# Norms of the past rows: from squares of row tiles on ScalarE to squares of the transposed tiles, added on GpSimd

## The chip, the cores and the metric

The kernel runs on the eight cores of one Trainium2 chip, each with its own TensorE (matmuls), VectorE (DVE), ScalarE (ACT), GpSimd (POOL), SyncE (SP, which here only issues transfers) and on-chip memories SBUF and PSUM. The cores do not talk to each other. The time of an execution is that of its slowest core, in device microseconds (us). The kernel before takes 254.67 us (median of three runs, 254.26 to 254.92).

## The reference, cut to what matters

One layer of a streaming encoder on 1024 tokens of 1024 features, float32. The front of it is what the change touches:

```python
h = rmsnorm(x)                       # x / sqrt(mean(x*x) + eps) * gain, per token
z = h @ W_in + b_in                  # split: attention q, k, v; mLSTM q, k, v, o; gates
mq, mk = silu(causal_dwconv(z's mLSTM q and k))
# attention over two chunks of 64; mLSTM: a state summed over all earlier tokens,
# weighted by exponential gates
x += concat(rmsnorm(att), rmsnorm(ml)) @ W_out
x += (silu(gate) * up) @ W_down      # gate, up: convolved h2 @ W_up
out = rmsnorm(x)
```

A core produces 128 tokens. For the mLSTM it also needs keys, gates and the weighted sum over the up to 894 tokens before its own; these are "the past".

## The kernel before, in words

Layout. The past comes in twice: as eight transposed tiles `xp` k = 0..7 (128 features on the partitions, 896 tokens along the row) and as seven row tiles `xt` (128 tokens on the partitions, 1024 features). The core's own 256 columns (its tokens and 128 before them) come as two tiles `xo`, four feature blocks each. The first key weights `wk` come in pieces of 256 columns, all later weights as blocks of 128 output columns (`w`, 512 KB each). All of them go through a ring of 15 SBUF slots. `LOADS` (L75) is the list of transfers in the order in which SP issues them; a transfer into a used slot waits until the slot's last reader is done (L383 to L391).

Past keys, for k = 0..7. ACT makes a rounded copy of the weights (`wk_hi`, L496) and of the tile times its gain (`xp_hi`, L503); DVE makes the remainders (`wk_lo`, L771, and `xp_lo`, L774), each from two operands in SBUF. TensorE multiplies hi by hi, hi by lo, lo by hi into four PSUM banks (L1187). After k = 3 and k = 7 it also computes the past gates from the raw tiles (L1195). None of this needs the norms: they are applied afterwards to the finished keys.

Norm of the own columns. ACT squares the `xo` tiles (L516), DVE adds the eight blocks (L797 to L799), TensorE sums over the partitions (L1200), ACT takes the root (L558, behind a table load), DVE inverts it (L803) and scales the eight blocks (L808). In between both engines go on with the hi and lo parts; the place of each of these steps in an engine's program is written by hand.

Norm of the past rows. ACT squares each row tile with a running sum along the row (L528, seven times), takes the root of the seven columns (L532), DVE inverts them (`rstd`, L820). TensorE turns the result into rows (L1217, `rstd_turned`), which ACT keeps and DVE multiplies onto the keys (L842).

Then TensorE multiplies the own columns with one weight block after another (`z_block`, L1150; the matmuls are L1147), first the two own key blocks MK and MK+1, and GpSimd only does small things: constants, a fold of convolution taps (`k_fold`, L440 to L446), masks (L463). The row tiles are needed again much later: ACT and DVE scale them by `rstd` (L510, L780) for the state matmuls (L1139 to L1141). Attention, output projection, up and down projection (L1482, L1491) follow.

An engine works its own list in order and waits at semaphores; `squares`, `x_squared`, `own_added` and so on in the code are such semaphores.

Of the kernel before, what the change touches and what calls it, by code (L numbers as in the profile page):

```python
# [5 lines left out]
ALU = mybir.AluOpType  # L6
# [53 lines left out]
for _name, _cols in (("g1", NK), ("b_in", ZT), ("g2", NK), ("g_att", 4), ("g_ml", ML_HEADS),  # L60
# [14 lines left out]
LOADS = [("xp", 0), ("w", 0), ("xp", 1), ("w", 1), ("xp", 2), ("xp", 3), ("xo", 0),  # L75
         ("xp", 4), ("xo", 1), ("xp", 5), ("xp", 6), ("xp", 7)]
LOADS += [("xt", i) for i in range(PT)]
LOADS += [("w", b) for b in range(MQ, UP)]

# [33 lines left out]
def hymba_kernel(nc, x_prior_t, x_own_t, x_rows, w_blocks, w_key, w_down, w_gate, vectors, rows4, ident_in, key_mask, v_bias,  # L113
                 final_g, x_res, out):
    with ExitStack() as ctx:
# [51 lines left out]
        xg = at(K_AT + 2 * (PR + 4) * 4, "xg", [NK, E])  # L167
        rstd_past = kc[:, 1, :]
        kp = at(K_AT, "kp", [PT, 2 * P])
        mt = at(K_AT + 2 * (PR + 4) * 4, "mt", [NK, 2 * P])  # L170
        junk = at(ROWS_AT, "junk", [D])
# [49 lines left out]
        ssq, root, rstd = sb("ssq", [P, PT]), sb("root", [P, PT]), sb("rstd", [P, PT])  # L221
# [29 lines left out]
        past_tops, past_shift = bank[5][0:ML_HEADS, 320:320 + P], bank[5][:, 480:480 + ML_HEADS]  # L251
        past_norms = (bank[7], bank[1])
# [19 lines left out]
        def half_of(h):  # L272
# [6 lines left out]
            log_room_made y_stored own_squared own_added own_summed own_rooted x_squared x_rooted x_rstd rstd_turned rstd_kept xo_made gates_done block_done z_made k_kept k_scaled k_folded k_conv k_made  # L279
# [93 lines left out]
        def _(sp):  # L373

            for n, (kind, k) in enumerate(LOADS):
# [19 lines left out]
                dst = raw[slot]  # L395
                if kind == "xp":
                    if k < 2:
                        c = past_part("head", k)
                        sp.dma_start(dst[:, c], x_prior_t[k][:, c]).then_inc(head_loaded[k], 16)
                    c = past_part(kind, k)  # L400
                    sp.dma_start(dst[:, c], x_prior_t[k][:, c]).then_inc(raw_loaded[slot], 16)  # L401
                    if k == 1:
                        sp.dma_start(gate_w[:, :, :], w_gate).then_inc(s["gate_w_loaded"], 16)
                    if k == 3:
# [11 lines left out]
        def _(pool):  # L416
# [57 lines left out]
        def _(act):  # L474
# [31 lines left out]
            def xt_high(i):  # L506

                act.wait_ge(s["gates_read"], NK)
                act.wait_ge(s["x_rstd"], 1)
                nc.scalar.activation(xt_hi[:, i, :], raw_of(("xt", i))[:, :], ACT.Copy, scale=rstd[:, i:i + 1])\  # L510
# [8 lines left out]
            squares = [0]  # L519

            def x_square(i):

                wait_raw(act, ("xt", i))
                src = raw_of(("xt", i))[:, :]
                if squares[0]:
                    act.wait_ge(s["x_squared"], squares[0])
                squares[0] += 1
                nc.scalar.activation(junk[:, :], src, ACT.Square, accum_out=ssq[:, i:i + 1]).then_inc(s["x_squared"], 1)  # L528

            def x_root():  # L530
                act.wait_ge(s["x_squared"], squares[0])
                nc.scalar.activation(root[:, :], ssq[:, :], ACT.Sqrt, bias=eps[:, :], scale=1.0 / D)\  # L532
                    .then_inc(s["x_rooted"], 1)
# [11 lines left out]

            high("wk", 2)
            high("xp", 2)
            high("wk", 3)
            high("xp", 3)
            act.wait_ge(s["mem_made"], 12)  # L550
            own_square(0)
            high("wk", 4)
            high("xp", 4)
            own_square(1)
            high("wk", 5)
            high("xp", 5)
            act.wait_ge(s["own_summed"], 1)
            nc.scalar.activation(own_root, bank[7][:, 0:W], ACT.Sqrt, bias=eps[:, :], scale=1.0 / D).then_inc(s["own_rooted"], 1)  # L558
            for item in SPLITS[14:]:
                high(*item)  # L560
# [14 lines left out]
            for i in range(PT):  # L575
                x_square(i)
            x_root()
# [180 lines left out]
        def _(dve):  # L758
# [35 lines left out]
            for item in SPLITS[6:12]:  # L794
                low(*item)
# [4 lines left out]
            for item in SPLITS[12:14]:  # L800
                low(*item)
            dve.wait_ge(s["own_rooted"], 1)
            after(nc.vector.reciprocal(own_root, own_root))  # L803
            for k in range(2):
                low("wk", 6 + k)
                low("xp", 6 + k)
# [327 lines left out]
        def _(pe):  # L1134
# [34 lines left out]
            for k in range(NK):  # L1169
# [28 lines left out]
                if k == 4:  # L1198
# [3 lines left out]
            pe.wait_ge(s["xo_made"], 2)  # L1202
            z_block(MK)
            z_block(MK + 1)
# [401 lines left out]
```

## Time and profile before

| what | value |
|---|---|
| profiled execution, slowest core | 254.71 us, of which 252.9 us from first to last instruction (core 2) |
| TensorE busy | 240.6 us, 95% of the span |
| VectorE, ScalarE, GpSimd busy | 157.5, 135.4 and 7.9 us |
| granted TensorE clock | 0.995 of full speed on core 2, no slice below 9 tenths until the last |
| transfers | 59.18 MB, 234 GB/s over the span |

The profile is of one execution. Its page lists the busy time of each engine, the span cut into 40 slices, the chain of work that ended last, and the costliest groups of instructions. A busy TensorE is not one at its peak, but it is one that waits for nothing. The spans of the eight cores lie between 251.4 and 252.9 us.

### The profile page before, as it was taken

The page shows a single profiled execution, that of the slowest core. Times are in us where ns is not written, and L with a number is a line of the kernel's source. Part 1 is how long each engine was busy: PE and PEld are TensorE (multiplying, and loading weights), DVE is VectorE, ACT ScalarE, POOL GpSimd, SP SyncE. Part 2 cuts the span into 40 slices and gives each one's busy share as a digit, 9 for nine tenths or more (in the row PEclk, how much of TensorE's full clock was granted, in tenths as well). Part 3 has the DMA queues.
Part 4 walks back from the last instruction along what each step waited for, and adds up shares of the span by engine and source line. Part 5 has one row for each costly group of instructions (what it writes and reads, how often), then busy time and mean ns, then how long its engine had stood idle before and what let it go on. Part 6 is the DMA issues. An engine that isn't in the chain of part 4 may idle for free.

```text
span 252.9 us, 4828 instructions; the slowest of 8 cores (251.4 to 252.9 us)
## 1 busy us (share of the span) xinstructions
PE 240.6 (95%) x1891; PEld 220.5 (87%) x1891; DVE 157.5 (62%) x363; ACT 135.4 (54%) x292; POOL 7.9 (3%) x35
## 2 busy tenths in 40 slices
PE   6896999999999899999999999999999999999991
PEld 6674769999998799899899999999999999999980
DVE  0546874969679994613443877776756666565652
ACT  4545976776798546213144554645444534544454
POOL 2030010000000020001000000000000000000000
PEclk9999999999999999999999999999999999999997
DMA  6999999989117741006999999999999999980002
GB/s 117 295 310 312 335 291 315 319 273 262 66 38 216 239 169 49 0 0 186 248 315 343 316 297 333 343 323 351 325 321 296 317 338 345 334 314 21 3 0 83
DMA packets 18254, 59.18 MB, mean 234 GB/s; under 512 B 2292, under 2 KB 3956, under 8 KB 18232
## 3 DMA queue, kind: packets, MB, share of 16 engines
q1 hardware_dynamic: 17432, 57.15, 70.9%
q0 software_dynamic: 368, 1.32, 1.9%
q10 hardware_dynamic: 432, 0.40, 0.5%
q8 instruction: 15, 0.25, 0.5%
q14 instruction: 7, 0.06, 0.1%
HBM read 58.34 MB, written 0.52 MB: 233 GB/s over the span
## 4 chain that ended last, share of the span: by engine, by line
PE 74%; DVE 8%; ACT 5%; DMA 5%; SPq 4%; issue 2%; DVEq 0%; ACTq 0%
PE ps L1482 31%; PE ps L1147 8%; PE ps L1491 7%; PE ps L1434 6%; DMA raw<-in_x_prior_t 5%; PE ps L1494 4%; PE ps L1139 2%; PE ps L1187 2%; PE ps L1140 2%; PE ps L1141 2%; PE ps L1421 1%; DVE kc L859 1%; DVE qk L869 1%; SPq L382 1%; SPq L401 1%
## 5 line engine op out<-in xcount | busy, mean ns | idle before, releaser
L1482 PEld LDWEIGHTS ps<-h,raw 128*128 128x128 f32 x480 | 55.9, 190 | 1.3
L1482 PE MATMUL ps<-h,raw 128*128 128x130 f32 x480 | 56.1, 274 | 0.0
L1147 PE MATMUL ps<-xo,raw 128*128 128x130 f32 (+2 forms) x288 | 37.5, 289 | 0.0
L1147 PEld LDWEIGHTS ps<-xo,raw 128*128 128x128 f32 x288 | 35.5, 191 | 1.3 <-issue 0.4
L1103 DVE TENSOR_TENSOR down_lo<-raw,down_hi 128x1024 fp32r<-128x1024 f32 x15 | 18.4, 1226 | 9.8 <-ACT down_hi L725 9.8
L1109 DVE SCALAR_TENSOR_TENSOR u_lift<-ps,vec,u_lift 128x128 f32<-128x128 f32 x42 | 14.7, 350 | 10.4 <-ACT u_lift L733 9.7
L733 ACT ACTIVATE u_lift<-ps,vec 128x128 f32<-128x128 f32 x21 | 9.6, 456 | 20.5 <-PE ps L1482 20.5
L1139 PE MATMUL ps<-kp_hi,xt_hi 128*128 128x256 f32 x56 | 16.6, 296 | 1.2 <-DVE kp_lo L989 0.6
L739 ACT ACTIVATE act_hi<-act_f 128x128 fp32r<-128x128 f32 x22 | 6.8, 310 | 20.2 <-DVE act_f L1117 20.2
L1482 PE MATMUL ps<-h,raw_rows 128*128 128x130 f32 x144 | 17.1, 275 | 0.0
L1482 PEld LDWEIGHTS ps<-h,raw_rows 128*128 128x128 f32 x144 | 16.7, 190 | 0.2
L1140 PE MATMUL ps<-kp_lo,xt_hi 128*128 128x256 f32 x56 | 15.8, 283 | 0.0
L1141 PE MATMUL ps<-kp_hi,xt_lo 128*128 128x256 f32 x56 | 15.8, 283 | 0.0
L725 ACT ACTIVATE down_hi<-raw 128x1024 fp32r<-128x1024 f32 x15 | 15.6, 1042 | 0.0
L1109 DVE SCALAR_TENSOR_TENSOR u_gate<-ps,vec,u_gate 128x128 f32<-128x128 f32 x42 | 14.6, 348 | 0.7
L1491 PE MATMUL ps<-down_hi,act_hi 128*128 128x512 f32 x42 | 14.8, 433 | 0.0
L774 DVE SCALAR_TENSOR_TENSOR xp_lo<-raw,vec,xp_hi 128x896 fp32r<-128x896 f32 (+2 forms) x10 | 9.6, 963 | 7.8 <-ACT xp_hi L503 7.8
L1494 PE MATMUL ps<-down_hi,act_lo 128*128 128x512 f32 x42 | 13.2, 395 | 0.0
L1491 PE MATMUL ps<-down_lo,act_hi 128*128 128x512 f32 x42 | 13.1, 394 | 0.0
L503 ACT ACTIVATE xp_hi<-raw,vec 128x896 fp32r<-128x896 f32 (+2 forms) x10 | 8.8, 892 | 7.8 <-DMA raw<-in_x_prior_t 7.7
L1139 PEld LDWEIGHTS ps<-kp_hi,xt_hi 128*128 128x128 f32 x56 | 10.7, 191 | 2.2 <-DVE kp_lo L989 2.0
L686 ACT ACTIVATE mt<-ps,vec 128x256 f32<-128x256 f32 x8 | 3.8, 475 | 16.5 <-PE ps L1141 16.5
(287 smaller groups left out, 434.0 us busy)
## 6 DMA issues: line engine op xcount, KB each, us to landing
raw<-in_w_blocks SPq DMA_DIRECT2D x54, 512.0 KB, 17.9
raw<-in_w_down SPq DMA_DIRECT2D x15, 512.0 KB, 19.5
raw_rows<-in_w_blocks SPq DMA_DIRECT2D x10, 512.0 KB, 19.3
raw<-in_x_rows SPq DMA_DIRECT2D x7, 512.0 KB, 15.8
raw_rows<-in_w_down SPq DMA_DIRECT2D x7, 512.0 KB, 19.3
raw<-in_x_prior_t SPq DMA_DIRECT2D x6, 448.0 KB, 11.9
raw_x<-in_w_blocks SPq DMA_DIRECT2D x4, 512.0 KB, 19.1
raw<-in_w_key SPq DMA_DIRECT2D x8, 128.0 KB, 8.3
```

What stands on the lines that cost most here:

```text
L725: nc.scalar.activation(down_hi[i % 3][:, :], raw_of(("down", i))[:, :], ACT.Copy).then_inc(s["down_hi_made"], 1)
L733: nc.scalar.activation(dst[i % 2][:, :], up_of(i, j)[:, 0:P], ACT.Identity, bias=column("b_ffn", c), scale=column("w_ffn", c * FFN_TAPS))\
L1103: nc.vector.tensor_tensor(down_lo[i % 3][:, :], raw_of(("down", i))[:, :], down_hi[i % 3][:, :].bitcast(F32), ALU.subtract).then_inc(s["do ...
L1109: ins = nc.vector.scalar_tensor_tensor(out=dst[i % 2][:, :], in0=up_of(i, n)[:, j:j + P], scalar=column("w_ffn", c * FFN_TAPS + j), in1=ds ...
L1139: mm(dst, a_hi, b_hi, start=first, stop=False, **how)
L1140: mm(dst, a_hi, b_lo, start=False, stop=False, **how)
L1141: return mm(dst, a_lo, b_hi, start=False, stop=last, **how)
L1147: ins = mm(dst, w_part(b, k), xo[:, k, first:], start=k == 0, stop=k == NK - 1)
L1434: ins = mm(bank[n % OUT_BANKS][:, 0:E], w_part(WOUT + n, k), mix, start=k == 0, stop=k == NK - 1)
L1482: ins = mm(up_bank(i, j)[:, 0:E], w_part(b, k), moving[:, k, :], start=k == 0, stop=k == NK - 1)
L1491: mm(bank[6 + n], a[:, :], w[:, n * HALF:(n + 1) * HALF], start=False, stop=False, skip_group_check=True)
L1494: ins = mm(bank[6 + n], a_lo[:, :], w_hi[:, n * HALF:(n + 1) * HALF], start=False, stop=i == FT - 1, skip_group_check=True)
```

## The change

Three things are done differently until the two own key blocks are through.

1. The past's squares. ACT squares each transposed tile after its hi part (`x_square(k)`, 896 columns): k = 0 straight into `square_sum`, the others in turn into two buffers `squares_of`. GpSimd adds each of these seven to `square_sum` (new loop, before `k_fold`), one after the other. Seven matmuls of one column each then sum over the partitions (`past_squares`), and ACT takes the root from PSUM. The seven squarings of row tiles and their running sums go. A buffer of squares is written again only after GpSimd has added it (`x_added`).
2. The transfers. `xp` 4 moves ahead of the first own tile and `xp` 5 ahead of the second; three small constants (110 KB) go behind `xp` 7; the row tiles are loaded in turns with the first weight blocks and no longer all ahead of them.
3. The own columns' norm. Its squares, additions, sum and root stand one place (the root two) later among the hi and lo parts, and the own key blocks are computed by halves, the first as soon as the first four feature blocks are scaled.

```diff
+for _i in range(PT):
+    LOADS += [("w", MQ + _i), ("xt", _i - 1)] if _i else [("w", MQ)]
...
+                        sp.wait_ge(s["x_squared"], m + 1)
...
+            for k in range(1, NK):
+                pool.wait_ge(s["x_squared"], k + 1)
+                if k > 1:
+                    pool.wait_ge(s["x_added"], k - 1)
+                nc.gpsimd.tensor_tensor(square_sum[:, :], square_sum[:, :], squares_of[:, k % 2, :], ALU.add)\
+                    .then_inc(s["x_added"], 1)
...
-                nc.scalar.activation(junk[:, :], src, ACT.Square, accum_out=ssq[:, i:i + 1]).then_inc(s["x_squared"], 1)
...
+            def x_square(k):
+
+                if k > 2:
+                    act.wait_ge(s["x_added"], k - 2)
+                dst = squares_of[:, k % 2, :] if k else square_sum[:, :]
+                nc.scalar.activation(dst, raw_of(("xp", k))[:, 0:PR], ACT.Square).then_inc(s["x_squared"], 1)
...
-                if k == 4:
+                if k == 6:
                     pe.wait_ge(s["own_added"], 1)
                     mm(bank[7][:, 0:W], ones[:, :], xo[:, 0, :], start=True, stop=True).then_inc(s["own_summed"], 1)
...
-            pe.wait_ge(s["xo_made"], 2)
-            z_block(MK)
-            z_block(MK + 1)
+            pe.wait_ge(s["own_rooted"], 1)
+            pe.wait_ge(s["x_added"], NK - 1)
+            for i in range(PT):
+                ins = mm(past_squares[:, i:i + 1], square_sum[:, i * P:(i + 1) * P], ones[:, 0:1], start=True, stop=True)
+            ins.then_inc(s["x_summed"], 1)
+            for n in range(2):
+                pe.wait_ge(s["xo_made"], n + 1)
+                for b in (MK, MK + 1):
+                    for k in range(4 * n, 4 * n + 4):
```

ScalarE before, from the first own tile to the row tiles' squares (`xo<-raw` is an own tile's square, `xo<-ps,eps` the own root, `junk,ssq` the row tiles' squares):

```order
L516 ACTIVATE xo<-raw 128x1024
L496 ACTIVATE wk_hi<-raw 128x256
L503 ACTIVATE xp_hi<-raw,vec 128x896
L516 ACTIVATE xo<-raw 128x1024
L496 ACTIVATE wk_hi<-raw 128x256
L503 ACTIVATE xp_hi<-raw,vec 128x896
L558 ACT_TABLE_LOAD
L558 ACTIVATE xo<-ps,eps 128x256
L496 ACTIVATE wk_hi<-raw 128x256
L503 ACTIVATE xp_hi<-raw,vec 128x896
L496 ACTIVATE wk_hi<-raw 128x256
L503 ACTIVATE xp_hi<-raw,vec 128x896
```

ScalarE now, from the second own tile (its square is L529; L537 is the square of a transposed tile, L571 the own root, L589 the root of the past):

```order
L529 ACTIVATE xo<-raw 128x1024
L508 ACTIVATE wk_hi<-raw 128x256
L515 ACTIVATE xp_hi<-raw,vec 128x896
L537 ACTIVATE squares_of<-raw 128x896
L508 ACTIVATE wk_hi<-raw 128x256
L515 ACTIVATE xp_hi<-raw,vec 128x896
L571 ACT_TABLE_LOAD
L571 ACTIVATE xo<-ps,eps 128x256
L537 ACTIVATE squares_of<-raw 128x896 x2
L589 ACTIVATE root<-ps,eps 128x7
```

The own root now stands behind the last hi part, and the last two squares of the past behind the own root.

GpSimd before, from the last constants to the fold of the taps:

```order
L436 MEMSET head_sel 128x1 x4
L440 ISA
L440 TENSOR_TENSOR k_fold<-vec 128x2
L442 TENSOR_TENSOR k_fold<-k_fold,vec 128x2 x2
L443 TENSOR_TENSOR k_fold<-k_fold,vec 128x2
```

GpSimd now, at the same place (`square_sum` and `squares_of` are the new buffers):

```order
L441 MEMSET head_sel 128x1 x4
L447 ISA
L447 TENSOR_TENSOR square_sum<-square_sum,squares_of 128x896 x7
L452 TENSOR_TENSOR k_fold<-vec 128x2
L454 TENSOR_TENSOR k_fold<-k_fold,vec 128x2 x2
L455 TENSOR_TENSOR k_fold<-k_fold,vec 128x2
```

Seven additions over 896 columns stand ahead of the fold of the taps; before, this engine had nothing as long in its list at this place.

## Rows read from the trace of the kernel before

**Rows 1.** The page's first part: busy time and share of the span.

```profile
PE 240.6 (95%) x1891; PEld 220.5 (87%) x1891; DVE 157.5 (62%) x363; ACT 135.4 (54%) x292; POOL 7.9 (3%) x35
```

**Rows 2.** Spans and granted clock of two of the cores.

```profile
core 2: 252.9 us, clock 0.995
core 3: 251.4 us, clock 0.994
```

**Rows 3.** Core 2, PE in time: start, length, line, operation, [idle before <-releaser].

```profile
12.81 1.08 PE L1187 MATMUL ps<-xp_hi,wk_hi 128*128 128x512 f32 x4 [0.57 <-ACT xp_hi L503]
...
20.94 1.08 PE L1187 MATMUL ps<-xp_hi,wk_hi 128*128 128x512 f32 x4 [1.12 <-ACT xp_hi L503]
...
24.69 0.70 PE L1200 MATMUL ps<-xo,ones 128*128 128x256 f32 x2 [1.04 <-DVE xo L799]
...
34.34 1.93 PE L1195 MATMUL ps<-raw,past_w 128*32 128x256 f32 x32
36.19 3.92 PE L1147 MATMUL ps<-xo,raw 128*128 128x134 f32 x32
...
41.25 0.98 PE L1217 MATMUL ps<-ident,rstd 128*128 128x128 f32 x7
```

**Rows 4.** The same view of core 3, the same place.

```profile
39.71 0.98 PE L1217 MATMUL ps<-ident,rstd 128*128 128x128 f32 x7
```

**Rows 5.** Core 4, all engines in time from 16.30 us.

```profile
16.34 0.20 POOL L443 TENSOR_TENSOR k_fold<-k_fold,vec 128x2 f32<-128x2 f32 x1
16.37 1.15 DVE L774 SCALAR_TENSOR_TENSOR xp_lo<-raw,vec,xp_hi 128x896 fp32r<-128x896 f32 x1 [1.72 <-ACT xp_hi L503]
...
16.61 0.96 POOL L444 TENSOR_TENSOR k_fold<-k_fold,vec 128x2 f32<-128x2 f32 x1
```

**Rows 6.** Core 2, DVE groups, 12 to 36 us: busy us, mean ns | idle before.

```profile
L774 DVE SCALAR_TENSOR_TENSOR xp_lo<-raw,vec,xp_hi 128x896 fp32r<-128x896 f32 x6 | 6.9, 1149 | 4.3 <-ACT xp_hi L503 4.3
L808 DVE SCALAR_TENSOR_TENSOR xo<-raw,vec,xo 128x256 f32<-128x256 f32 x8 | 3.3, 477 | 0.0
L771 DVE TENSOR_TENSOR wk_lo<-raw,wk_hi 128x256 fp32r<-128x256 f32 x5 | 2.1, 422 | 2.4 <-ACT wk_hi L496 2.4
...
L797 DVE TENSOR_TENSOR xo<-xo 128x1024 f32<-128x1024 f32 x1 | 1.2, 1226 | 0.2 <-ACT xo L516 0.2
L798 DVE TENSOR_TENSOR xo<-xo 128x512 f32<-128x512 f32 x1 | 0.7, 692 | 0.0
L799 DVE TENSOR_TENSOR xo<-xo 128x256 f32<-128x256 f32 x1 | 0.4, 426 | 0.0
```

**Rows 7.** Core 2, POOL groups of the whole span.

```profile
L463 POOL TENSOR_SCALAR_AFFINE_SELECT decay<-decay 128x520 f32<-128x520 f32 x1 | 0.6, 646 | 24.9 <-ACT decay L692 24.9
...
L433 POOL MEMSET z_ak<- 128x512 f32 x1 | 0.5, 515 | 0.0
...
L443 POOL TENSOR_TENSOR k_fold<-k_fold,vec 128x2 f32<-128x2 f32 x1 | 0.2, 196 | 0.1
```

**Rows 8.** Core 2, PE in time around 99 us.

```profile
98.71 0.50 PE L1371 MATMUL ps<-ones,n_part 128*128 128x1 f32 x4
99.07 0.31 PE L1375 MATMUL ps<-ident,zv 128*128 128x128 f32 x1
```

**Rows 9.** Core 2, ACT groups, 8 to 40 us.

```profile
L528 ACT ACTIVATE junk<-raw 128x1024 f32<-128x1024 f32 x7 | 7.4, 1060 | 1.9 <-DMA raw<-in_x_rows 1.6
L503 ACT ACTIVATE xp_hi<-raw,vec 128x896 fp32r<-128x896 f32 x6 | 6.2, 1041 | 4.6 <-DMA raw<-in_x_prior_t 4.6
...
L558 ACT ACT_TABLE_LOAD x1 | 1.3, 1283 | 0.0
...
L558 ACT ACTIVATE xo<-ps,eps 128x256 f32<-128x256 f32 x1 | 0.5, 478 | 0.0
```

**Rows 10.** Core 2, line L401, the transfer of `xp` 6 alone.

```profile
L401 SPq DMA_DIRECT2D raw<-in_x_prior_t x1: 452/452/452, 12.2 to 12.2; - x1
...
DMA to landing us min/median/max: 13.4/13.4/13.4
```

More of the change, by code:

```diff
@@ L71 @@
 ROWS4 = BIAS_ROWS
[L75 to L78, printed above, removed]
+LOADS = [("xp", 0), ("w", 0), ("xp", 1), ("w", 1), ("xp", 2), ("xp", 3), ("xp", 4), ("xo", 0),
+         ("xp", 5), ("xo", 1), ("xp", 6), ("xp", 7)]
+for _i in range(PT):
+    LOADS += [("w", MQ + _i), ("xt", _i - 1)] if _i else [("w", MQ)]
+LOADS += [("w", MQ + PT), ("xt", PT - 1)]
+LOADS += [("w", b) for b in range(MQ + PT + 1, UP)]
 VALUE_ORDER = (0, 2, 1, 3)
@@ L167, in hymba_kernel @@
         xg = at(K_AT + 2 * (PR + 4) * 4, "xg", [NK, E])
+        squares_of = at(K_AT + 2 * (PR + 4) * 4, "squares_of", [2, PR])
         rstd_past = kc[:, 1, :]
@@ L220, in hymba_kernel @@
         zeros4 = sb("zeros4", [ML_HEADS, E])
-        ssq, root, rstd = sb("ssq", [P, PT]), sb("root", [P, PT]), sb("rstd", [P, PT])
+        root, rstd = sb("root", [P, PT]), sb("rstd", [P, PT])
         small = sb("small", [ML_HEADS, 4])
@@ L278, in hymba_kernel @@
             act_hi_made act_lo_made down_hi_made down_lo_made gate_w_loaded gain_loaded res_loaded mem_made
-            log_room_made y_stored own_squared own_added own_summed own_rooted x_squared x_rooted x_rstd rstd_turned rstd_kept xo_made gates_done block_done z_made k_kept k_scaled k_folded k_conv k_made
+            log_room_made y_stored own_squared own_added own_summed own_rooted x_squared x_added x_summed x_rooted x_rstd rstd_turned rstd_kept xo_made gates_done block_done z_made k_kept k_scaled k_folded k_conv k_made
             zc_masked qk_tap0
@@ L544, in _ @@
             high("xp", 1)
+            x_square(0)
             high("wk", 2)
             high("xp", 2)
+            x_square(1)
             high("wk", 3)
             high("xp", 3)
+            x_square(2)
+            high("wk", 4)
+            high("xp", 4)
+            x_square(3)
             act.wait_ge(s["mem_made"], 12)
             own_square(0)
-            high("wk", 4)
-            high("xp", 4)
-            own_square(1)
             high("wk", 5)
             high("xp", 5)
+            x_square(4)
+            own_square(1)
+            high("wk", 6)
+            high("xp", 6)
+            x_square(5)
+            high("wk", 7)
+            high("xp", 7)
             act.wait_ge(s["own_summed"], 1)
             nc.scalar.activation(own_root, bank[7][:, 0:W], ACT.Sqrt, bias=eps[:, :], scale=1.0 / D).then_inc(s["own_rooted"], 1)
-            for item in SPLITS[14:]:
-                high(*item)
+            x_square(6)
+            x_square(7)
             act.wait_ge(s["vec_loaded"], 16)
@@ L573, in z_keep @@
                 ins.then_inc(s["z_made"], 1)
-            for i in range(PT):
-                x_square(i)
-            x_root()
+            act.wait_ge(s["x_summed"], 1)
+            nc.scalar.activation(root[:, :], past_squares, ACT.Sqrt, bias=eps[:, :], scale=1.0 / D).then_inc(s["x_rooted"], 1)
             act.wait_ge(s["gates_done"], 1)
@@ L793, in _ @@
             ins.then_inc(s["past_w_made"], 1)
-            for item in SPLITS[6:12]:
+            for item in SPLITS[6:14]:
                 low(*item)
@@ L799, in _ @@
             nc.vector.tensor_tensor(xo[:, 0, :], xo[:, 0, :], xo[:, 1, :], ALU.add).then_inc(s["own_added"], 1)
-            for item in SPLITS[12:14]:
+            for item in SPLITS[14:]:
                 low(*item)
@@ L1197, in _ @@
                     ins.then_inc(s["gates_read"], 1)
-                if k == 4:
+                if k == 6:
                     pe.wait_ge(s["own_added"], 1)
                     mm(bank[7][:, 0:W], ones[:, :], xo[:, 0, :], start=True, stop=True).then_inc(s["own_summed"], 1)
-            pe.wait_ge(s["xo_made"], 2)
-            z_block(MK)
-            z_block(MK + 1)
+            pe.wait_ge(s["own_rooted"], 1)
[7 more added lines that the diff above has]
+                    for k in range(4 * n, 4 * n + 4):
+                        ins = mm(z_psum(b)[:, 0:Z], w_part(b, k), xo[:, k, Z0:], start=b == MK and k == 0, stop=k == NK - 1,
+                                 skip_group_check=True)
+                    if n:
+                        ins.then_inc(s["block_done"], 1)
             pe.wait_ge(s["past_on_dve"], DVE_DID["past_copied"])
```

19 lines of the change are left out of this document (4 added, 15 removed).

## The prediction, as made before the changed kernel ran

> **What bounds the kernel now.** I read the busy shares first. TensorE is busy 95% of the span [rows 1], so an edit pays only where TensorE waits, or where it takes work from TensorE, and it costs wherever it makes TensorE wait. TensorE in order of time then shows where it waits. From 12.81 to 36.19 us it works through the eight tiles of the past; there it stands idle 1.12 us before the fifth tile (k = 4), for ACT's hi part, and 1.04 us for DVE's sum of the own squares [rows 3]. From 36.19 on it runs without a stop through the two own key blocks, gates and other small matmuls to the transposes of `rstd` at 41.25 [rows 3], 5.06 us later.
>
> The third view is the cores beside each other. On core 2 the transposes start at 41.25 and the span ends at 252.9; on core 3 they start at 39.71 and the span ends at 251.4 [rows 2 to 4]. The rest is 211.65 us on the one and 211.69 on the other, and on all eight cores it lies between 211.6 and 211.8, though the fronts differ by 1.5 us. So what the front gains or loses arrives at the end one to one, and the question is only when the transposes of `rstd` start. The profiled execution took 254.71 us, 1.8 more than the span and 0.04 more than the median of 254.67; I add the shift to 254.71.
>
> **What goes and what comes, cheap parts first.** ACT loses seven squares of row tiles with their running sums, 7.4 us busy [rows 9], behind the last hi part. TensorE runs through that time, so this is worth nothing by itself. ACT gets eight squares of 896 columns, by the 1.06 us for 1024 some 0.93 each, between the hi parts. Six of them, 5.6 us, stand ahead of the last hi part, where its idle before L503 alone adds up to 4.6 us [rows 9]; the microsecond that may not fit delays a hi part that TensorE, busy with the tile before, does not yet want. That cover is gone where ACT has to wait for GpSimd.
>
> Transfers: `xp` 4 and 5 come one own tile earlier, which removes the two idle stretches, at most 2.2 us. `xp` 6 landed at 12.2 + 13.4 = 25.6 [rows 10]; without the 110 KB of constants ahead of it I put it at 25.2. The weights of the next blocks come earlier than before and the row tiles later; these are first read behind the transposes and most of the query blocks, so I cost that at nothing. If the cover went, ACT's first L510 would wait, and that would show.
>
> TensorE gets seven one-column sums. Two such sums start 0.36 us before the next instruction [rows 8]: 7 times 0.18 is 1.26, with the last one's 0.25 of length 1.5 us. They stand in front of the own key blocks, so from the start of these sums to the transposes it is 1.5 + 5.06 = 6.56 us. Running the blocks by halves costs no matmul more.
>
> **The additions on GpSimd.** No such instruction is in the trace. The nearest is L463, 520 columns read and written in 0.65 us, so 896 in 1.12; that is the lower end, since an addition reads two tiles. A second pass at the same price makes 2.24, the upper end. L433 only writes, 512 columns in 0.52, so 896 in 0.90 [rows 7]. I take L463's price plus one such pass, 1.12 + 0.90 = 2.0 us, seven times, one after the other: 14 us.
>
> The Trainium skill, GPSIMD Engine Reference, section Performance versus the Vector engine, gives 4497 ns for a two-input addition of 2048 float32 columns; scaled to 896 that is an estimate of 1.97 us. By it the sum below would come out 0.2 us lower.
>
> What decides is beside what they run. At 16.61 GpSimd's L444, two columns wide, takes 0.96 us, where L443 just before took 0.20: DVE's L774, which reads two tiles in SBUF, runs from 16.37 to 17.52, and L444 ends 0.05 us after it [rows 5]. The same happens on seven of the eight cores, each time to the instruction that meets L774; on core 3 none meets it. So a GpSimd instruction that reads SBUF gets no share while such a DVE instruction runs: one path serves one at a time. Whether DVE also waits for GpSimd the rows leave open, since L443's two columns are read in no time.
>
> The Trainium skill, SBUF — State Buffer, section Who interferes with whom, has the rule: a DVE instruction with two SBUF inputs and a GpSimd instruction that reads SBUF keep each other out, and whichever starts first holds the shared pair to its end. The trace agrees for GpSimd's side (0.96 against 0.20); for DVE's side no row shows it. By the rule the sum is the 260.5 below, without that side the 256.4 of the first rival.
>
> From the row alone: what cannot overlap must queue, whoever goes first. So I add up what has to pass between the second square of the past and the last addition.
> - Start: TensorE's k = 2 begins at 12.81 with the hi part [rows 3], ACT squares tile 1 next: 13.7.
> - Seven additions: 14.0.
> - Lo parts of k = 3 to 7: 5 x (0.42 + 1.15) = 7.85 [rows 6].
> - Own squares added: 1.23 + 0.69 + 0.43 = 2.35 [rows 6].
> - Scaling the own blocks: 3.3 [rows 6], of which about a quarter, 0.8, comes before the last addition.
> - Queued DVE instructions overlap a little: eight L808 of 0.477 are 3.3 busy, 0.065 less each; for twelve others I take off 0.8.
> - A hole in which the path is empty: the last two additions need squares that ACT makes only behind the own root. From the end of the own additions, two pairs of lo parts are 3.1. TensorE needs until 0.42 + 1.15 for `xp_lo` 6, a third of k = 6 (0.9 of 2.7, less the overlap 0.8), the own sum (0.70 less the overlap, 0.6), then ACT's table load and root 1.28 + 0.48 [rows 9] and a square 0.93: 5.7. The hole is 5.7 - 3.1 = 2.6.
>
> Sum: 13.7 + 14.0 + 7.85 + 2.35 + 0.8 - 0.8 + 2.6 = 40.5 us for the last addition. Then 6.56: transposes at 47.1 instead of 41.25, a shift of 5.8 us. The other ways there end sooner: scaled own blocks at about 43.4 are wanted for the second half at 40.5 + 1.5 + 1.9 = 43.9, and DVE's copies of the keys, which the transposes wait for too, have from then until 47.1. So **260.5 us**, 2.3% more. The new waits hold others too: DVE's lo parts behind an addition hold TensorE's k, and `x_square` behind `x_added` holds ACT's next hi part; both are inside the queue just added up. With 2.24 an addition, 7 x 0.24 more, 262.2; with fewer collisions than a full queue, down to 258.5.
>
> **Rivals.**
> - The additions take 2.0 us but neither lengthen DVE nor are lengthened by it, but for the start. Then the end of the line decides: `xp` 6 lands 25.2, hi part 1.04, k = 6 2.7 (20.94 to 24.69 less the idle), own sum 0.6, root 1.76, square 0.93: 32.2; two additions 4.0, a wait of 0.4 behind one L808, then 6.56: 43.2, a shift of 1.9, 256.6; without the wait 256.2. I take 256.4. For it: in seven collisions L774 kept its 1.15. Against it: the stretched 0.96.
> - The other side: additions at the one-input price, 1.12 us, that slip between DVE's instructions. 32.2 + 2.24 + 6.56 = 41.0, 0.25 sooner, 254.5; at the least TensorE's own work, 32.2 for k = 7 (25.2 + 1.04 + 2.7 + 0.6 + 2.7), 1.9 for the gates, 6.56: 40.7, 254.1. The place is the last addition ahead of the seven sums; it decides from below about 1.2 us an addition. For it: DVE is idle 4.3 us before L774 [rows 6], room for some of them. Against: two tiles are read. The two idle stretches that the new order of transfers removes are spent on the 1.5 us of sums and on the later own root, which is why even this case gains next to nothing.
> - The change keeps TensorE fed better than I read, with `xp` 6 landing a microsecond sooner on top of short additions: 253.4.
>
> **How the numbers follow.** Full queue, 258.5 to 262.2: 0.54. First rival, 255.5 to 257.5: 0.22. Second, 254.1 to 255.0: 0.16. Third: 0.08. A difference below 0.3% (0.76 us) can't be told from none; faster means below 253.9, slower above 255.4. That gives faster 0.08, within 0.16, slower 0.76. The range leaves out the third and the top of the first: 254.1 to 262.2; the likeliest case's own is 258.5 to 262.2.
>
> **What would show it.** Right: seven GpSimd additions of about 2 us, some longer by a DVE instruction; lo parts (L774's successor) that start late or take 2 to 3 us; TensorE waiting for DVE's `xp_lo` in k = 3 to 6 instead of for ACT; the seven sums near 40.5 and the transposes near 47. The first rival: lo parts at 1.15 as before and the sums near 36. The second: additions near 1.1 and the transposes at or before 41. I am wrong altogether if the rest after the transposes is no longer 211.7 us, or if a later wait, such as one for a row tile, appears.

## The result, and the profile after

The changed kernel takes 263.57 us against 254.67 of the kernel before, the median of three executions of each on one chip, and the ratio of their means is 1.0363, with a 95% interval from 1.0318 to 1.0407. (In some timed executions of most kernels, the kernel before among them, part of the cores ran at a lower granted clock, 0.81 from about 45 to 200 us in the profiled ones; these are left out, here one of four of either kernel, with which the medians would be 264.06 and 254.79, and of one kernel below, which had no others, only the cores at full clock are read.) The forecast was 260.5, at most 262.2; the direction was right and the size was not.

The first part of the page of the changed kernel, and the slices of its clock (40 slices of 6.5 us, each digit the granted TensorE clock in tenths):

```profile
PE 247.3 (94%) x1905; PEld 227.9 (87%) x1905; DVE 169.2 (65%) x363; ACT 134.2 (51%) x286; POOL 23.9 (9%) x42
...
PEclk9999896899999999999999999999999999999997
```

Against [rows 1], GpSimd is busy 16.0 us longer; the seven additions take 15.6 of it, where 14 were forecast. DVE is busy 11.7 us longer, though its instructions are the same 363 in number. TensorE too is busy 6.7 us longer, with almost the work it had. The last row says why: in the fifth slice and in the seventh and eighth, between 26 and 52 us, TensorE was granted less than its full clock. In the kernel before no slice but the last showed that.

Spans by core, of which two are read below:

```profile
core 2: 258.8 us, clock 0.988
...
core 6: 261.8 us, clock 0.975
```

TensorE in order of time, core 6, the slowest (start, length, line, operation, [idle before <-releaser]; L1197 are the past's keys, L1215 the seven sums, L1221 the own key blocks by halves, L1237 the transposes of `rstd`):

```profile
30.40 1.84 PE L1197 MATMUL ps<-xp_hi,wk_lo 128*128 128x512 f32 x4 [2.53 <-DVE wk_lo L783]
...
40.22 2.69 PE L1215 MATMUL ps<-ones,square_sum 128*128 128x1 f32 x14 [1.63 <-POOL square_sum L447]
42.77 6.21 PE L1221 MATMUL ps<-xo,raw 128*128 128x134 f32 x32
...
50.12 0.98 PE L1237 MATMUL ps<-ident,rstd 128*128 128x128 f32 x7
```

The same view of core 2:

```profile
40.52 1.69 PE L1215 MATMUL ps<-ones,square_sum 128*128 128x1 f32 x14 [1.62 <-POOL square_sum L447]
42.07 3.90 PE L1221 MATMUL ps<-xo,raw 128*128 128x134 f32 x32
...
47.11 0.98 PE L1237 MATMUL ps<-ident,rstd 128*128 128x128 f32 x7
```

Both cores wait some 1.6 us for the last addition and start the sums within 0.3 us of each other. Then core 2 needs what the forecast said, 6.6 us to the transposes, and is there at 47.1. Core 6 needs 9.9. The waits answer to those of [rows 3]: the two of before, 1.12 for a transfer's hi part and 1.04 for the own squares, are gone, and 2.53 for DVE and 1.63 for GpSimd stand in their place.

Stretches of core 6, then of core 2 (us; busy time of PE, PEld, DVE, ACT and POOL; then the granted clock, the DMA share and GB/s):

```profile
28.00:30.40 2.40, 0.00 (x0) 0.00 (x1) 2.37 (x4) 1.98 (x2) 1.00 (x1) 1.00 0.98 357
30.45:33.80 3.35, 3.35 (x9) 2.98 (x10) 2.36 (x3) 0.00 (x0) 0.00 (x0) 0.50 0.86 304
...
40.70:47.50 6.80, 6.80 (x32) 6.80 (x33) 4.65 (x13) 0.27 (x1) 3.04 (x11) 0.50 0.79 205
```

```profile
42.10:46.00 3.90, 3.90 (x36) 3.85 (x35) 3.55 (x10) 0.27 (x1) 2.18 (x8) 1.00 0.87 247
```

The 0.50 is the lower of the clock's two levels, 1.2 instead of 2.4 GHz. Core 6 has it twice, each time behind a wait, and each time TensorE is busy all through: it works, at half speed. All eight cores have a first such stretch from about 29 to 32 us on, some 3.4 us long, and twice that on cores 1 and 3; the second is missing on core 2, about 3.4 us long on cores 1, 3, 4, 5 and 7, and 6.8 on cores 0 and 6. In that order the transposes start: 47.1; 47.8 to 49.5; 50.1. The fall does not always come as a wait ends: the second stretch starts 0.5 to 2.8 us behind the wait for the last addition, with TensorE at work in between, and on core 3 the first starts 1.3 us before its wait is over. From there the rest is 211.6 to 211.8 us on every core, as before.

VectorE on core 6, four instructions in order of time, and behind them four of GpSimd's seven additions (the last row holds two):

```profile
14.01 2.26 DVE L783 TENSOR_TENSOR wk_lo<-raw,wk_hi 128x256 fp32r<-128x256 f32 x1
...
19.58 3.01 DVE L786 SCALAR_TENSOR_TENSOR xp_lo<-raw,vec,xp_hi 128x896 fp32r<-128x896 f32 x1
22.51 2.34 DVE L783 TENSOR_TENSOR wk_lo<-raw,wk_hi 128x256 fp32r<-128x256 f32 x1
...
27.08 2.47 DVE L810 TENSOR_TENSOR xo<-xo 128x512 f32<-128x512 f32 x1
```

```profile
13.75 2.24 POOL L447 TENSOR_TENSOR square_sum<-square_sum,squares_of 128x896 f32<-128x896 f32 x1 [11.56 <-ACT squares_of L537]
...
22.42 2.14 POOL L447 TENSOR_TENSOR square_sum<-square_sum,squares_of 128x896 f32<-128x896 f32 x1 [0.79 <-ACT squares_of L537]
...
35.73 4.34 POOL L447 TENSOR_TENSOR square_sum<-square_sum,squares_of 128x896 f32<-128x896 f32 x2 [6.73 <-ACT squares_of L537]
```

What took 0.42, 1.15 and 0.69 in [rows 6] takes 2.3, 3.0 and 2.5 when it starts beside an addition; the low of the key weights from 14.01 ends at 16.27, the addition from 13.75 at 15.99. This is the side of the mutual holding that no row of before showed. The Trainium skill has it in SBUF — State Buffer, section Who interferes with whom, and this trace agrees: 0.42 became 2.26 to 2.34. Additions that had not themselves to wait for VectorE take 2.14 to 2.24 us on this core. The estimate of 1.97 worked out from the Trainium skill, GPSIMD Engine Reference, section Performance versus the Vector engine, is 0.2 below that, and the measurement decides.

### The profile page after: what moved, and what is told of

The parts are those of the page before. It is cut to its first block, busy times and chain, and to the rows that moved or that the text cites. A ratio compares the mean times of both kernels' runs of the same rounds, so it can differ in the third digit from the quotient of the medians.

```text
span 261.8 us, 4856 instructions; the slowest of 8 cores (258.8 to 261.8 us)
## 1 busy us (share of the span) xinstructions
PE 247.3 (94%) x1905; PEld 227.9 (87%) x1905; DVE 169.2 (65%) x363; ACT 134.2 (51%) x286; POOL 23.9 (9%) x42
## 4 chain that ended last, share of the span: by engine, by line
PE 72%; DVE 15%; ACT 4%; DMA 3%; issue 2%; POOL 2%; SPq 1%; DVEq 0%; ACTq 0%; POOLq 0%
PE ps L1502 30%; PE ps L1511 7%; PE ps L1157 6%; PE ps L1454 6%; PE ps L1514 3%; DMA raw<-in_x_prior_t 3%; DVE wk_lo L783 3%; DVE xp_lo L786 2%; PE ps L1149 2%; PE ps L1221 2%; PE ps L1150 2%; PE ps L1151 2%; POOL square_sum L447 2%; PE ps L1441 1%; DVE kc L869 1%
## 5 line engine op out<-in xcount | busy, mean ns | idle before, releaser
L1157 PE MATMUL ps<-xo,raw 128*128 128x130 f32 (+2 forms) x256 | 33.6, 290 | 0.0
L1157 PEld LDWEIGHTS ps<-xo,raw 128*128 128x128 f32 x256 | 31.8, 191 | 0.9
L1149 PE MATMUL ps<-kp_hi,xt_hi 128*128 128x256 f32 x56 | 16.6, 297 | 1.2 <-DVE kp_lo L999 0.6
L447 POOL TENSOR_TENSOR square_sum<-square_sum,squares_of 128x896 f32<-128x896 f32 x7 | 15.6, 2233 | 22.3 <-ACT squares_of L537 22.0
L737 ACT ACTIVATE down_hi<-raw 128x1024 fp32r<-128x1024 f32 x15 | 15.6, 1041 | 0.0
L786 DVE SCALAR_TENSOR_TENSOR xp_lo<-raw,vec,xp_hi 128x896 fp32r<-128x896 f32 (+2 forms) x10 | 11.4, 1147 | 3.6 <-ACT xp_hi L515 3.6
L1514 PE MATMUL ps<-down_hi,act_lo 128*128 128x512 f32 x42 | 13.2, 395 | 0.0
L783 DVE TENSOR_TENSOR wk_lo<-raw,wk_hi 128x256 fp32r<-128x256 f32 x8 | 9.0, 1124 | 5.1 <-ACT wk_hi L508 5.1
```

The costliest lines, as they stand in the source:

```text
L447: nc.gpsimd.tensor_tensor(square_sum[:, :], square_sum[:, :], squares_of[:, k % 2, :], ALU.add)\
L783: ins = nc.vector.tensor_tensor(wk_lo[:, k, :], key_piece(k), wk_hi[:, k, :].bitcast(F32), ALU.subtract)
L786: ins = nc.vector.scalar_tensor_tensor(out=xp_lo[:, k, c], in0=raw_of(("xp", k))[:, c], scalar=column("g1", k), in1=xp_hi[:, k, c].bitcast ...
L1149: mm(dst, a_hi, b_hi, start=first, stop=False, **how)
L1157: ins = mm(dst, w_part(b, k), xo[:, k, first:], start=k == 0, stop=k == NK - 1)
L1514: ins = mm(bank[6 + n], a_lo[:, :], w_hi[:, n * HALF:(n + 1) * HALF], start=False, stop=i == FT - 1, skip_group_check=True)
```

## Experiments

Nine kernels were run, one of them twice, each beside the kernel before on the same chip. The transposes are those of `rstd`, over the eight cores of the profiled execution.

| kernel | ratio to before (95%) | transposes start, us |
|---|---|---|
| before | 1 | 39.7 to 41.3 |
| changed | 1.0363 (1.0318 to 1.0407) | 47.1 to 50.1 |
| two-column additions | 1.0026 (0.9999 to 1.0053) | 39.1 to 41.0 |
| order of transfers and own tiles only | 1.0018 (0.9990 to 1.0047) | 39.0 to 40.1 |
| additions on VectorE | 1.0187 (1.0157 to 1.0217) | 42.1 to 45.6 |
| additions on VectorE, wait filled | 1.0063 (1.0042 to 1.0083) | 41.6 to 42.6 |
| changed, second wait filled | 1.0260 (1.0233 to 1.0287) | 45.3 to 47.6 |
| changed, both waits filled (twice) | none | 45.0 to 46.6 |
| before, with idle additions | 1.0286 (1.0264 to 1.0308) | 46.1 to 48.4 |
| one-tile copies | 1.0217 (1.0194 to 1.0240) | 43.9 to 46.9 |
| additions in quarters | 1.0390 (1.0351 to 1.0429) | 49.5 to 51.3 |

**Two-column additions.**

```diff
-                nc.gpsimd.tensor_tensor(square_sum[:, :], square_sum[:, :], squares_of[:, k % 2, :], ALU.add)\
+                nc.gpsimd.tensor_tensor(square_sum[:, 0:2], square_sum[:, 0:2], squares_of[:, k % 2, 0:2], ALU.add)\
```

> The changed kernel with GpSimd's seven additions cut from 896 columns to 2, every wait and every other instruction as it was; it leaves out the squares of row tiles 1 to 7 for all but two of past's rows. Theory (GpSimd's additions and VectorE's two-input instructions keep each other out, TensorE waits for both, and its clock falls behind these waits): with the additions gone VectorE's lows of the key weights are back at 0.42 us, TensorE waits less than 1.2 us at any place between 12 and 40 us, its granted clock stays at 1.0 until the transposes, which start at 40.0 to 41.2 us, and the time is 253.6 to 255.0 us. Rival (the order of the transfers, the own tiles a place later, or the halves of the key blocks are what costs): the time stays above 257 us and the transposes start after 43 us.

Core 0, TensorE in order of time:

```profile
34.35 1.72 PE L1215 MATMUL ps<-ones,square_sum 128*128 128x1 f32 x14
35.94 3.90 PE L1221 MATMUL ps<-xo,raw 128*128 128x134 f32 x32
...
40.97 0.98 PE L1237 MATMUL ps<-ident,rstd 128*128 128x128 f32 x7
```

No idle stands ahead of the sums, sums and blocks have the lengths of core 2 above, and no core shows a low stretch before the transposes. Two details missed: three cores wait longer than 1.2 us in front, 1.33 to 1.45 us for ACT's hi part near 13 us, and the transposes start from 39.1 on, sooner than expected. So the length of the additions carries nearly the whole loss; sums, squares on ACT and the new order together cost 0.3% by the middle of the interval and 0.5% by its upper end.

**Order of transfers and own tiles only.** The kernel before with the changed `LOADS` up to the last `xp`, the constants behind it, the own norm one place later and the key blocks by halves; the row tiles are squared and loaded as before.

```diff
-LOADS = [("xp", 0), ("w", 0), ("xp", 1), ("w", 1), ("xp", 2), ("xp", 3), ("xo", 0),
-         ("xp", 4), ("xo", 1), ("xp", 5), ("xp", 6), ("xp", 7)]
+LOADS = [("xp", 0), ("w", 0), ("xp", 1), ("w", 1), ("xp", 2), ("xp", 3), ("xp", 4), ("xo", 0),
+         ("xp", 5), ("xo", 1), ("xp", 6), ("xp", 7)]
...
-                if k == 4:
+                if k == 6:
                     pe.wait_ge(s["own_added"], 1)
...
```

> The kernel before with one half of the change: the changed order of the transfers, the constants behind the last row tile, the own tiles and their norm a place later, the key blocks by halves; past's norms are made as in the kernel before. Theory (these parts cost nothing, and the whole loss is that of the squares): the time is 253.8 to 255.0 us, a ratio of 0.996 to 1.001 to the kernel before, with the transposes at 40.5 to 41.5 us. Rival (the later own tiles hold the key blocks and the gates back): a ratio above 1.004, over 255.8 us.

Measured 1.0018, the interval reaching from 0.999 to 1.0047: these parts cost nothing that can be measured, and they win nothing either. In the profiled execution the transposes start at 39.0 to 40.1 us, sooner than the 40.5 to 41.5 expected and than the 39.7 to 41.3 before, without a gain in the timed runs.

**Additions on VectorE.** GpSimd's loop goes; VectorE gets the same additions, each one row tile behind.

```diff
+            def add_square(k):
+                dve.wait_ge(s["x_squared"], k + 1)
+                if k > 1:
+                    dve.wait_ge(s["x_added"], k - 1)
+                nc.vector.tensor_tensor(square_sum[:, :], square_sum[:, :], squares_of[:, k % 2, :], ALU.add)\
+                    .then_inc(s["x_added"], 1)
...
```

> The changed kernel with the same seven additions of 896 columns, issued by VectorE, each one row tile behind the lows, instead of by GpSimd. Theory (it is the two engines keeping each other out that costs, not the additions as such): each takes about 1.15 us, as the lows of that size do, no low of the key weights is above 0.6 us, the last addition ends at 35 to 38 us instead of 40.1, the transposes start at 42 to 45 us, and the time is 255.5 to 258.5 us, under the changed kernel by 5.5 us or more. Rival (the additions are too much work ahead of the sums, on whichever engine): VectorE runs as late as GpSimd did, the last addition ends after 39 us, and the time is 260 us or more.

Core 5: VectorE's groups from 8 to 36 us (busy us, mean ns | idle before), and TensorE in order of time:

```profile
L793 DVE TENSOR_TENSOR square_sum<-square_sum,squares_of 128x896 f32<-128x896 f32 x7 | 7.6, 1087 | 0.1
L776 DVE TENSOR_TENSOR wk_lo<-raw,wk_hi 128x256 fp32r<-128x256 f32 x7 | 3.0, 422 | 0.2 <-ACT wk_hi L501 0.2
```

```profile
35.71 2.20 PE L1221 MATMUL ps<-ones,square_sum 128*128 128x1 f32 x14 [1.68 <-DVE square_sum L793]
37.77 6.72 PE L1227 MATMUL ps<-xo,raw 128*128 128x134 f32 x32
```

An addition takes 1.09 us here, not 2.2, and lengthens nothing: the lows stay at 0.42, ahead of the last addition TensorE waits at most 0.72 us for VectorE, and the last addition ends at 34.7 to 35.6 us. Up to there the theory is right. The time is not: 259.07 us, where 255.5 to 258.5 was expected, since behind the wait of 1.68 us the key blocks take 6.72 us instead of 3.9. Seven of the eight cores show it, with 5.57 to 6.83 us; on core 0, behind the same wait, the clock stays full and the transposes start at 42.1. GpSimd adds nothing here, so what slows sums and blocks is not the path that it shares.

**Filling the waits.** The waits are left, but TensorE multiplies the ones tile by itself into an unused part of a bank while it would stand idle.

```diff
+            def fill(count):
+                for _ in range(count):
+                    mm(bank[7][:, 384:384 + P], ones[:, :], ones[:, :], start=True, stop=True)
...
+                    if k == 6 and n_term == 1:
+                        fill(10)
...
             pe.wait_ge(s["own_rooted"], 1)
+            fill(7)
             pe.wait_ge(s["x_added"], NK - 1)
```

With both fillings in the changed kernel:

> The changed kernel with matrix products of the ones tile with itself into an unused part of a bank, 10 ahead of the second group of row tile 6 and 7 ahead of the seven sums, so that TensorE has work while it waits there; nothing else is changed. Theory (what lies above the forecast is TensorE's clock, which falls behind these waits): the waits of 2.5 and 1.6 us are mostly filled, the granted clock stays at 1.0 through row tile 6, the sums and the key blocks, the seven sums take 1.5 to 1.8 us instead of 2.7, the key blocks 3.8 to 4.0 instead of 6.05, the transposes start at 46.5 to 47.6 us on every core, and the time is 260 to 261.5 us. Rival (the sums and the key blocks are slow for another reason, as a path that they share with GpSimd or the transfers): they take as long as before, and the time is 263 to 265 us or, with the fillers in the way, more.

The same kernel once more:

> The kernel with both fillings once more, for a time of undisturbed executions. In its first profile the additions ended at 38.4 to 39.7 us and the transposes started at 45.0 to 46.3 us on all cores, at full clock, and the six undisturbed spans were 256.8 to 257.9 us. Theory: with 1.8 us around the span the time is 259.0 to 260.3 us, a ratio to the kernel before of 1.017 to 1.022. Rival (the loss above the forecast does not come from the clock): 262 us or more.

Its time stays open both times, for the reason given with the result. In the two profiles ten cores ran at full clock to the end, with spans of 256.7 to 258.3 us; with the 1.8 around the slowest of them that makes about 260.1, an estimate. In the executions without a profile four such cores had spans of 258.7 to 260.0 us, two of them with a mean clock of 0.988 and 0.989, so a low stretch is not excluded there and the time may be up to 1.7 us above that. The slowest of the ten, core 7 of the second run:

```profile
38.38 1.83 PE L1174 MATMUL ps<-ones 128*128 128x128 f32 x14
40.04 1.65 PE L1222 MATMUL ps<-ones,square_sum 128*128 128x1 f32 x14
41.56 3.90 PE L1228 MATMUL ps<-xo,raw 128*128 128x134 f32 x32
...
46.60 0.98 PE L1244 MATMUL ps<-ident,rstd 128*128 128x128 f32 x7
```

Sums and blocks have their short lengths on all sixteen cores, and no core is at 0.50 between 6 and 45 us. The additions end earlier as well, at 38.4 to 39.9 us instead of 39.4 to 41.0: the sixth row tile no longer runs at half clock, so that the own sum, the own root and the last two squares behind it come sooner. The transposes start at 45.0 to 46.6 us, sooner than the 46.5 to 47.6 first expected.

With only the second filling:

> The changed kernel with only the second of the two fillings: 7 products of the ones tile ahead of the seven sums, none at row tile 6. Theory (each wait brings its own fall of the clock, and the forecast missed the second one): the granted clock is low once, for some 3.4 us from 29 to 32 us on, and stays at 1.0 from 37 us to the transposes; the additions end where they did (39.4 to 41.0 us by core), the seven sums take 1.6 to 1.7 us, the key blocks 3.9, the transposes start at 46.2 to 47.8 us, the spans are 257.8 to 259.5 us and the time 259.5 to 261.3 us. Rival (the first fall is what slows the rest, or the sums and blocks stay slow for another reason): the transposes stay at 48 to 50 us and the time at 262.5 us or more.

It took 261.0 and 261.43 us, a ratio of 1.026. Core 2, with the latest transposes of this run:

```profile
41.05 1.62 PE L1220 MATMUL ps<-ones,square_sum 128*128 128x1 f32 x14
42.53 3.90 PE L1226 MATMUL ps<-xo,raw 128*128 128x134 f32 x32
...
47.57 0.98 PE L1242 MATMUL ps<-ident,rstd 128*128 128x128 f32 x7
```

The granted clock on the same core, in the order of the stretches above:

```profile
40.00:44.00 4.00, 4.00 (x38) 4.00 (x38) 4.00 (x11) 0.27 (x1) 3.62 (x13) 1.00 0.35 96
```

The second low stretch is gone on all eight cores; five still have the first. That cores 3, 6 and 7 lack the first as well, though they wait 2.53 us and more at row tile 6, was not expected, nor that the additions end at 38.7 to 40.2 us, up to 0.8 sooner than in the changed kernel. Seven small products, which compute nothing and shorten no wait (on core 2 they end 1.0 us behind the last addition), take about 2.6 us off the time by the two ratios, some 1.3 more or less by their intervals, and bring it near to where the forecast put it.

And with the additions on VectorE:

> The changed kernel with the seven additions on VectorE (as in the run before of that kind) and the 7 products of the ones tile ahead of the seven sums. Theory: VectorE's additions end at 34.7 to 35.6 us as they did, the wait of 1.7 us ahead of the sums is filled, the granted clock stays at 1.0, and the transposes follow 6.6 us after the last addition on every core: 41.3 to 42.4 us, spans of 253.0 to 254.2 us, a time of 254.8 to 256.0 us, a ratio to the kernel before of 1.001 to 1.006. Rival (with the additions on VectorE the fall of the clock has another cause): the time stays at 258 us or more.

```profile
35.94 1.71 PE L1226 MATMUL ps<-ones,square_sum 128*128 128x1 f32 x14
37.51 3.92 PE L1232 MATMUL ps<-xo,raw 128*128 128x134 f32 x32
```

That is core 1, with the latest transposes: 6.72 on the slowest core without the filling has become 3.92. Ratio 1.0063, just above the expected interval (256.22 us where at most 256.0 was expected). The clock did not stay full everywhere: core 2 shows 0.50 from 13.2 to 16.6 us, behind a wait of 1.75 us for ACT's hi part, but its sums and key blocks are as short as the others'. This is the fastest form found of norms from transposed tiles, and it is still behind the kernel before.

**Additions that nobody needs.** The kernel before with seven additions of constants on GpSimd.

```diff
+            for n in range(2):
+                nc.gpsimd.memset(kc[:, n, :], 1.0).then_inc(s["x_added"], 1)
+            for k in range(1, NK):
+                pool.wait_ge(s["hi_made"], SPLITS.index(("xp", k)) + 1)
+                pool.wait_ge(s["x_added"], k + 1)
+                nc.gpsimd.tensor_tensor(kc[:, 0, :], kc[:, 0, :], kc[:, 1, :], ALU.add).then_inc(s["x_added"], 1)
...
             act.wait_ge(s["rstd_turned"], 1)
+            act.wait_ge(s["x_added"], NK + 1)
```

> The kernel before with seven additions of 896 columns on GpSimd, of constants, each let go when a row tile's high part is made; nothing that the result needs reads them, and only ScalarE's copy of past's norms, behind the transposes, waits for the last. Theory (the additions hold VectorE, whoever reads them): each takes 2.1 to 2.5 us, VectorE's lows of the key weights or of row tiles beside them take 1.5 us and more over their 0.42 and 1.15, TensorE waits for them where it did not, the transposes start at 43.5 to 46.5 us and the time is 257 to 260.5 us. Rival (the loss comes only from the chain of squares, additions and sums; GpSimd's idle time is free): VectorE's instructions keep their lengths, the transposes start at 39.7 to 41.5 us and the time is 254.0 to 255.3 us.

Measured 262.01 us, more than either theory said. Core 3, one addition, the VectorE instruction that starts beside it, and TensorE's longest wait:

```profile
21.38 2.11 POOL L443 TENSOR_TENSOR kc<-kc 128x896 f32<-128x896 f32 x1 [2.92 <-ACT xp_hi L510]
```

```profile
21.34 3.10 DVE L782 SCALAR_TENSOR_TENSOR xp_lo<-raw,vec,xp_hi 128x896 fp32r<-128x896 f32 x1 [0.70 <-ACT xp_hi L510]
```

```profile
28.56 0.70 PE L1208 MATMUL ps<-xo,ones 128*128 128x256 f32 x2 [2.99 <-DVE xo L807]
```

3.10 us instead of 1.15 for an instruction that depends on nothing of GpSimd's, and that by the rows starts 0.04 us ahead of the addition. The mechanism needs no dependence; the rival is out. The expected time was again too low, and at least in part because it was worked out at full clock: behind the waits every core shows 0.50 once for some 3.4 us, five of them from about 37 us on and three from 27 or 28.

**One tile read instead of two.**

```diff
-                nc.gpsimd.tensor_tensor(square_sum[:, :], square_sum[:, :], squares_of[:, k % 2, :], ALU.add)\
+                nc.gpsimd.tensor_scalar(square_sum[:, :], squares_of[:, k % 2, :], 1.0, None, ALU.mult)\
```

> The changed kernel with each of GpSimd's seven additions replaced by a copy, times one, of the same 896 columns, which reads one tile instead of two; it leaves the adding out, so past's norms hold the last tile's squares alone. Rival theories of the holding: if any read of GpSimd from the memory keeps VectorE's two-input instructions out, the lows of the key weights beside a copy still take over 1 us, and the time is 257 us or more. If only an instruction of GpSimd that reads two tiles does, these lows stay at 0.42 to 0.5 us, VectorE is never more than 1 us behind its times in the kernel before, and the time is 254.0 to 256.5 us, by where the last copy ends.

Core 6, VectorE's lows of the key weights and GpSimd's copies from 12 to 38 us, and TensorE behind them:

```profile
L783 DVE TENSOR_TENSOR wk_lo<-raw,wk_hi 128x256 fp32r<-128x256 f32 x5 | 3.4, 679 | 1.0 <-ACT wk_hi L508 1.0
```

```profile
L447 POOL TENSOR_SCALAR square_sum<-squares_of 128x896 f32<-128x896 f32 x7 | 18.0, 2568 | 16.6 <-ACT squares_of L537 16.3 <-POOL square_sum L447 0.3
```

```profile
36.94 2.08 PE L1215 MATMUL ps<-ones,square_sum 128*128 128x1 f32 x14 [2.56 <-POOL square_sum L447]
38.88 6.84 PE L1221 MATMUL ps<-xo,raw 128*128 128x134 f32 x32
```

Neither rival is right as it stood. The lows take 0.68 us on average, between their 0.42 and the 1.54 of the changed kernel: VectorE is held, but for some 0.65 us at a time and not for the length of a copy. Two of the five lows take 1.07 us; they start some 0.25 us behind a copy and end as if let go some 0.9 us behind its start, and a low that starts 0.85 us behind a copy keeps its 0.43. So what the prediction took as a rule, that whichever of the two starts first holds the other off to its end, does not hold for this copy; the measurement decides. The copies are longer than the additions, 2.57 us, so that the last ends at 36.8 and TensorE waits 2.56 us; behind that the key blocks take 6.84. The time of 260.3 us is therefore no evidence of holding. Why a copy holds VectorE for a part of its length only stays open; it is another operation, and not only one that reads a tile less, so the run does not show which of the two matters.

**Additions in quarters.**

```diff
+                for c in range(4):
+                    c = slice(c * PR // 4, (c + 1) * PR // 4)
+                    ins = nc.gpsimd.tensor_tensor(square_sum[:, c], square_sum[:, c], squares_of[:, k % 2, c], ALU.add)
+                ins.then_inc(s["x_added"], 1)
```

> The changed kernel with each of GpSimd's seven additions in four pieces of 224 columns, one behind the other; nothing is left out. Theory (the two engines take turns by instructions): a piece takes 0.5 to 0.7 us, VectorE gets in between two pieces, so that its lows of the key weights take 0.42 to 1.2 us instead of 2.3, TensorE's wait at row tile 6 falls under 1.3 us and the first low stretch of its clock is gone on most cores; the additions as a whole take no less and end at 39.5 to 42 us, so that the wait ahead of the sums and the second low stretch remain: 261 to 265 us. Rival (the two share the memory's path at a lower rate rather than take turns): the lows still take over 1.5 us each beside the pieces, and TensorE waits at row tile 6 as long as before.

Core 1, the slowest:

```profile
L785 DVE TENSOR_TENSOR wk_lo<-raw,wk_hi 128x256 fp32r<-128x256 f32 x5 | 4.1, 821 | 0.7 <-ACT wk_hi L510 0.7
```

```profile
40.33 3.12 PE L1217 MATMUL ps<-ones,square_sum 128*128 128x1 f32 x14 [4.84 <-POOL square_sum L449]
43.32 6.85 PE L1223 MATMUL ps<-xo,raw 128*128 128x134 f32 x32
```

The lows fall to 0.82 us, TensorE's wait at row tile 6 to 0.89 (0.88 to 1.90 over the cores, on three of them above the 1.3 expected), and the first low stretch is gone on six cores. But the path is as full as before, and the last addition ends at 39.5 to 40.2: TensorE is done sooner, waits 4.84 us for the sums and finds its clock at 0.50 again. Smaller pieces only move the wait.

## Why the prediction was wrong, step by step

- That the front's shift carries to the end one to one: right. The rest behind the transposes is 211.6 to 211.8 us on every core.
- The price of an addition, 2.0 us: 2.14 to 2.24 without company, near the upper bound of 2.24, and 15.6 us for all seven instead of 14.
- That the additions and VectorE's two-input instructions exclude each other, both ways: right, shown in the changed kernel and, without any dependence, by the additions that nobody needs.
- The queue's sum, 40.5 us for the last addition: measured 39.4 to 41.0, 40.07 on the slowest core. It came out partly by two errors against each other. The sum knew no half clock; where both waits were filled the additions ended at 38.4 to 39.9, so the queue itself was put 0.6 to 2.1 us too late, although the additions were dearer than their term, and the fall of the clock at row tile 6, which was not in the sum, made up for it. That 40.5 came out is in this part luck.
- Cheap parts, transfers and own tiles at nothing: right, ratios 1.0018 and 1.0026 with intervals that include 1.
- **The step that failed: 6.56 us from the last addition to the transposes.** It put the seven sums at 1.5 us and the rest at the 5.06 of [rows 3], both read in stretches in which TensorE came from work at full clock. On core 6 it was 9.9 us: from 40.22 to 42.77 for the sums, 6.05 for the key blocks against 3.76, and 1.30 for the rest as before. On core 2, the one core whose clock stayed up, it was 6.59, and the transposes started at the forecast 47.1. The prediction took the wait ahead of the sums into account as a wait, but not that TensorE is slower behind it; its upper end of 262.2 moves with the price of an addition alone, and no rival had a price for the clock.

That the clock is the cause, and not something that accompanies it, is what the fillings show: with the additions and the wait for them left in place, the sums took 1.6 to 1.7 us and the blocks 3.9 on every profiled core. Why one core falls behind a wait and another doesn't is open: in the kernel with VectorE's additions all eight cores waited 1.7 us there, and seven fell.

Where the 9.2 us went, then, by the ratios: 1.6 are left with VectorE's additions and the wait filled (1.0063), for sums and for additions that end later than TensorE's own work; about 2.6 are the second fall of the clock (1.0363 against 1.0260); and the 5.0 between 1.0260 and 1.0063 are for having GpSimd make the additions, the holding of VectorE and the first fall together. How much of that is the first fall is only hinted at: with the second filling alone, the three cores without it have spans of 257.0 to 257.7 us, the three that have it and stay at full clock afterwards 258.5 to 259.2.

## What to carry to other kernels

Work moved to an idle GpSimd is not free where VectorE reads two tiles beside it: add up both engines' times on that path as one queue, and compare with the same work on VectorE (1.09 us an addition here against 2.2). Where a change makes TensorE wait, look at the granted clock behind the wait, and price the next few microseconds at both levels; a sum that holds only at full clock needs the other end in its range. A filling that keeps TensorE at work shows in one run whether the clock or the wait is at fault.

## What the runs showed of the hardware

- In these kernels the granted clock fell to 0.50 around waits of TensorE, within one or up to 2.8 us behind it, and stayed there for some 3.4 or 6.8 us (once, at the 4.84 us of the quarters, 10.2, the first 1.1 of them still in the wait); key blocks of 3.9 us took up to 6.85. Not every wait brought a fall: no core fell ahead of the transposes in the kernel before, with waits of up to 1.59 us, or with two-column additions, up to 1.45, and with the second filling three cores came out of 2.53 us at full clock.
- An addition on GpSimd holds VectorE's two-input instruction for its whole length (2.26 us instead of 0.42); a one-tile copy, though longer itself (2.57 us), lengthens it by some 0.65 and only near the copy's start.
- Cut in quarters, additions and VectorE's instructions take turns one by one: 28 pieces of 0.91 us on average, 24.6 us in sum where seven whole ones took 15.6, and yet the last ended no later.
